# Two score products of the latents' attention A on half of TensorE's rows each, from one tensor of keys

## The chip, the cores and the metric

The kernel runs on all 8 cores of one Trainium2 chip (two dies of four cores). The time is device microseconds of the slowest core, from its first to its last instruction with what lies around it. Every core runs the same program on its own share of the tokens.

## What is computed

A trunk of two layers for two groups of requests: prompt tokens (context) and latent tokens (samples). Layer 0 has two attentions side by side, A (grouped queries, 8 heads of 64, 2 heads of keys) and B (latent attention, 96 = 64 + 32 per head); layer 1 has a windowed attention; each layer ends in a gated convolution FFN. The change is in A of the latents:

```python
def even_mixer(h, w_in, g_qn, g_kn, ..., rope, ctx):
    q_a, k_a, v_a, cq, ckv, kpe = jnp.split(h @ w_in, SPLIT_E, axis=-1)
    q_a = rmsnorm(q_a.reshape(B, T, N_HEADS_A, HEAD_DIM), g_qn)   # 8 heads of 64
    k_a = rmsnorm(k_a.reshape(B, T, N_KV_A, HEAD_DIM), g_kn)      # 2 heads of 64
    ...
    k_all = jnp.concatenate([k_a, ctx[0]], axis=1)                # 2048 own + 512 context
    o_a = dense_attention_blocked(q_a, k_all, v_all, HEAD_DIM ** -0.5)
    ...
def softmax_attend(q, k, v, scale, ...):
    s = jnp.einsum('bqhgd,bthd->bhgqt', q, k) * scale
    p = jax.nn.softmax(s, axis=-1)
    return jnp.einsum('bhgqt,bthd->bqhgd', p, v)
```

## The kernel before

Activations lie transposed: features on the 128 partitions, tokens along the free dimension. A core computes 772 latent queries (its 512 and a halo) against all 2560 keys. KaT holds the keys of attention A: the first head of keys ("half" 0) on partitions 0 to 63, the second (half 1) on 64 to 127. QaT[:, m] holds a pair of query heads in the same way, one on each half, so that half's scores are a contraction over 64 partitions.

Before the change both score products contract over all 128 partitions, and each is given keys in which the other half is zero. KaZ is a second tensor: its upper partitions are copied from KaT by a DMA on SP's queue (L1583, kvb_sync), its lower ones set to zero by POOL (L1593, kvb_pool); once the copy has landed (semaphore ld_kaz), POOL sets KaT's own upper partitions to zero (L1598). kaz_set counts the two memsets, and the first unit waits for both. The same function of POOL sets the columns of ones in Vb (L1595), from which the sum of a row of the softmax comes as part of the product with V.

These set-up instructions lie beside the projection of the keys and values of attention B: TensorE's products at L1543 and L1550, with the results cast to KbT by ScalarE and VectorE (L1563, L1573) and to Vb by both (L1555).

Then comes pair_attention with 16 units in a row: units 0 to 7 are attention A (four pairs of heads, two pieces of 386 queries each), units 8 to 15 attention B. A unit has 20 tiles of 128 keys. The order of TensorE's work is written out by at_tensor: for tile t the two score products (L943, one for each half, into two neighbouring banks of PSUM), then, three tiles late (lag=3), the two products of tile t-3 with V (L927, function pv), and in some tiles a piece of the modulation behind them (mod_part, L357: four products with 2 columns; three blocks of four pieces in units 0 to 3, from tile 6 on in unit 0, and two blocks in units 4 to 7). Three pairs of banks take turns for the scores (slots=3), and one pair accumulates the result. ScalarE (at_scalar) waits for a tile's scores, makes one exponential of both halves (L979, 128x772) into one of five pt buffers, and so frees the pair of banks. At the end of a unit VectorE (copy_out) copies the two accumulators out (L1017), which lets TensorE start the next unit's first product with V, and then normalises (L1025 to L1028). Beside unit 5 VectorE also makes eight pieces of h2p (h2_part, L1648 and L1651), which stand in its queue ahead of that unit's copies.

The function that builds the tiles is latent_units:

```python
tiles = [(128, [(half, k(m, half, t), q(m, half, a, b), 0, b - a) for half in range(2)], 0, b - a, None)
         for t in range(nkt)]
```

and attention A gives it k and q as they stand in the diff. The prompt's attention (prompt_units, 512 tokens in two sequences) is built from the same helper with other slices: its attention A takes partitions 64*half to 64*half + 64 of Kap and Qap, four products of 256 columns for each tile, and its attention B 96 partitions.

Of the kernel before, what the change touches and what calls it, by code (L numbers as in the profile page):

```python
# [8 lines left out]
BF16 = mybir.dt.bfloat16  # L9
# [18 lines left out]
NK0 = NFULL + NCTX  # L28
# [9 lines left out]
def cdiv(a, b):  # L38
    return (a + b - 1) // b
# [134 lines left out]
def build_program():  # L174
    nc = bass.Bass("TRN2", target_bir_lowering=False)
    T, V, A, G, Y = nc.tensor, nc.vector, nc.scalar, nc.gpsimd, nc.sync
# [42 lines left out]
    with st:  # L219
        sigs = {}  # L220

        def sig(name):
            sigs[name] = Sig(st.enter_context(nc.semaphore(name)))
            return sigs[name]

        mem = Mem(nc, cdiv(nc.sbuf_base, 64) * 64, 16512 + 212800)
# [60 lines left out]
        rp_g, rp_done = sig("rp_g"), sig("rp_done")  # L287
        p_kb, p_cb, p_kpe, p_vb = sig("p_kb"), sig("p_cb"), sig("p_kpe"), sig("p_vb")
        s_pe, s_qb, s_kpe, s_ones = sig("s_pe"), sig("s_qb"), sig("s_kpe"), sig("s_ones")
# [7 lines left out]
                                                                  sig("ff_c3"), sig("ff_silu"), sig("ff_s"), sig("ff_act"))  # L297
        y_done = sig("y_done")
        pad_set = sig("pad_set")
        ld_kaz, kaz_set = sig("ld_kaz"), sig("kaz_set")  # L300
        cp_acc, cp_sum = sig("cp_acc"), sig("cp_sum")
        h2_mul, h2_done = sig("h2_mul"), sig("h2_done")

# [248 lines left out]
        for ci in range(2):  # L552
            a, b, kb = CHUNKS[ci]
# [17 lines left out]
        for ci in range(2):  # L571
            a, b, kb = CHUNKS[ci]
# [516 lines left out]
        def prompt_units(npair, q, k, v, scale, out, ready, sink=lambda m: None):  # L1089

            units = []
            for m in range(npair):
# [3 lines left out]
                      for half in range(2) for s_ in range(2) for kt in range(2)]  # L1096
# [4 lines left out]
        units = prompt_units(4, lambda m, half, a, b: Qap[64 * half:64 * half + 64, m, a:b],  # L1101
                             lambda m, half, a, b: Kap[64 * half:64 * half + 64, a:b],
                             lambda m, t, half: Vap[:, t, 64 * half:64 * half + 128], SC_A, lambda m: OTp[:, m, :],
                             lambda m: [(hq[m].empty, hq[m].done), (p_kb.sem, 1), (p_vb.sem, 2)])
# [9 lines left out]
        for ci in range(2):  # L1114
            a, b, kb = CHUNKS[ci]
# [80 lines left out]
        KaT = mem.alloc("KaT", [NK0], BF16)  # L1196
        QaT = mem.alloc("QaT", [4, TS], BF16)
        ckvn = mem.alloc("ckvn", [2, NK0], BF16)
        kpeT = mem.alloc("kpeT", [NK0], BF16)
        QbT = mem.alloc("QbT", [8, TS], BF16)  # L1200
# [319 lines left out]
        mem.free("rs0", "rs1", "rs2", "tm0", "tm1", "tm2", "sqt0", "sqt1", "sqt2", "sqt3", "rst0", "rst1", "rst2")  # L1520
        wa = [mem.alloc("wa%d" % i, [8, 256], BF16, top=True) for i in range(3)]
        KbT = [mem.alloc("KbT0", [2, NK0], BF16)]
        KaZ = mem.alloc("KaZ", [NK0], BF16, top=True)
        KbT += [mem.alloc("KbT%d" % i, [2, NK0], BF16) for i in range(1, 3)]
        Vb = mem.alloc("Vb", [NK0 // 128, 4, 192], BF16)
        KbT.append(mem.alloc("KbT3", [2, NK0], BF16))
# [51 lines left out]
        def kvb_sync():  # L1578

            Y.wait_ge(s_kpe.sem, s_kpe.n)  # L1580
            Y.wait_ge(ld_ctx.sem, ld_ctx.n)
            Y.wait_ge(s_at["c1"].empty, s_at["c1"].done)
            Y.dma_start(out=KaZ[64:128, :], in_=KaT[64:128, :]).then_inc(ld_kaz.sem, ld_kaz.dma())  # L1583
            for h in range(8):
                Y.dma_start(out=kb(h)[64:96, :], in_=kpeT[64:96, :]).then_inc(ld_kpe.sem, ld_kpe.dma())

        def kvb_pool():
            G.wait_ge(rp_done.sem, rp_done.n)
            G.wait_ge(s_kpe.sem, s_kpe.n)
            for k in range(12, 15):  # L1590
                mod_load(k)
            G.wait_ge(s_at["c1"].empty, s_at["c1"].done)
            G.memset(KaZ[0:64, :], 0.0).then_inc(kaz_set.sem, kaz_set.one())  # L1593
            G.wait_ge(kaz_set.sem, 1)
            G.memset(Vb[:, :, :, 64:128], 1.0).then_inc(s_ones.sem, s_ones.one())  # L1595
            G.wait_ge(s_ones.sem, s_ones.n)
            G.wait_ge(ld_kaz.sem, 16)
            G.memset(KaT[64:128, :], 0.0).then_inc(kaz_set.sem, kaz_set.one())  # L1598

        V.wait_ge(s_at["c1"].empty, s_at["c1"].done)  # L1600
        A.wait_ge(s_at["c1"].empty, s_at["c1"].done)
# [7 lines left out]
        tmx = mem.alloc("tmx", [512], F32)  # L1609
# [8 lines left out]
        def latent_units(q, k, v, scale, out):  # L1618
            units = []
            for m in range(4):  # L1620
                for (a, b) in nchunks(TS):
                    tiles = [(128, [(half, k(m, half, t), q(m, half, a, b), 0, b - a) for half in range(2)], 0, b - a, None)
                             for t in range(nkt)]
                    units.append(dict(scale=scale, w=b - a, tiles=tiles, pv=full_pv(nkt, lambda t, half: v(m, t, half), b - a),
                                      out=out(m, a, b), ready=[]))
            return units

        units = latent_units(lambda m, half, a, b: QaT[:, m, a:b],
                             lambda m, half, t: (KaT, KaZ)[half][:, t * 128:(t + 1) * 128],
                             lambda m, t, half: Va[:, t, 64 * half:64 * half + 128], SC_A, lambda m, a, b: OTs[:, m, a:b])  # L1630
        units += latent_units(lambda m, half, a, b: QbT[0:96, 2 * m + half, a:b],
                              lambda m, half, t: kb(2 * m + half)[0:96, t * 128:(t + 1) * 128],
                              lambda m, t, half: Vb[:, t, m, 64 * half:64 * half + 128], SC_B, lambda m, a, b: OTs[:, 4 + m, a:b])
        units[0]["ready"] = [(rp_done.sem, rp_done.n), (s_ones.sem, s_ones.n), (kaz_set.sem, 2)]
        units[8]["ready"] = [(hkb[-1][3].empty, hkb[-1][3].done), (hvb[-2].empty, hvb[-2].done), (hvb[-1].empty, hvb[-1].done),
                             (ld_kpe.sem, ld_kpe.n), (s_qb.sem, s_qb.n)]
        todo = list(range(12, 48))
# [29 lines left out]
        again = []  # L1667
        pair_attention(units, False, lag=3, npt=5, beside=beside, pad=8, late=late, slots=3)
        woute = again[0]
        mem.free("wa0", "wa1", "wa2", "KaZ", "tmx", "QbT", "KbT0", "KbT1", "KbT2", "KbT3", "Vb")  # L1670


        sqr[:] = [mem.alloc("sqr%d" % i, [512], BF16) for i in range(4)]
# [416 lines left out]
        units = []  # L2090
        for m in range(8):
            for a, b in qcs:
# [3 lines left out]
                for j in range(NK1T):  # L2096
                    lo, hi = max(a, K1T * j - 256), min(b, K1T * j + K1T)
                    if lo < hi:
# [4 lines left out]
                       for i, (v_, t, nk) in enumerate(vs) for half in range(2)]  # L2103
                units.append(dict(scale=SC_C, w=b - a, tiles=tl, pv=pvs, out=OTs[:, m, a:b], sink=(m, m + 8), one=True, pool=True,
                                  ready=[(rp_done.sem, rp_done.n), (sv[1].empty, sv[1].done), (c_t.sem, 1), (ld_ctx1.sem, ld_ctx1.n)]))
# [363 lines left out]
```

## Time and profile before

| what | us |
|---|---|
| median of 3 runs (lowest, highest) | 1356.53 (1356.48, 1356.64) |
| the profiled execution | 1357.14 |
| its span, slowest core (4) | 1356.1 |
| its span, fastest core (1) | 1347.0 |
| busy: TensorE products, ScalarE, VectorE, POOL (core 4) | 1161.6, 779.9, 719.9, 118.2 |
| share of the chain that ended last: TensorE, VectorE, ScalarE | 72%, 10%, 6% |
| score products of the whole kernel on that chain (L943) | 9% |

PE stands for TensorE's products and PEld for its weight loads, DVE for VectorE, ACT for ScalarE, POOL for GpSimd, SP for SyncE. Products are pipelined: a row's duration reaches from a product's start to its modelled end, so the distance of two starts is what one costs in a stream, and the busy times of two groups overlap. The granted clock is a share of full speed. Where a timeline row stands for several instructions (x4), its time goes from the first start to the last end.

### The profile page before, as it was taken

The page shows a single profiled execution, that of the slowest core. Times are in us where ns is not written, and L with a number is a line of the kernel's source. Part 1 is how long each engine was busy: PE and PEld are TensorE (multiplying, and loading weights), DVE is VectorE, ACT ScalarE, POOL GpSimd, SP SyncE. Part 2 cuts the span into 40 slices and gives each one's busy share as a digit, 9 for nine tenths or more (in the row PEclk, how much of TensorE's full clock was granted, in tenths as well). Part 3 has the DMA queues.
Part 4 walks back from the last instruction along what each step waited for, and adds up shares of the span by engine and source line. Part 5 has one row for each costly group of instructions (what it writes and reads, how often), then busy time and mean ns, then how long its engine had stood idle before and what let it go on. Part 6 is the DMA issues. An engine that isn't in the chain of part 4 may idle for free.

```text
span 1356.1 us, 24741 instructions; the slowest of 8 cores (1347.0 to 1356.1 us)
## 1 busy us (share of the span) xinstructions
PE 1161.6 (86%) x7414; PEld 654.7 (48%) x7479; DVE 719.9 (53%) x1276; ACT 779.9 (58%) x1310; POOL 118.2 (9%) x187
## 2 busy tenths in 40 slices
PE   2677778689889999899999999988678999898995
PEld 1333344235545555445555555546444554547862
DVE  0368455562463433467666621176666888437742
ACT  2466557659988999564343311177676666334421
POOL 1040000030000000000000000000001121101100
PEclk8787888789999999999999999989898999999998
DMA  9992302245533743254333062650102565808911
GB/s 180 190 193 58 80 16 71 86 96 93 95 64 63 125 78 64 36 102 79 63 63 63 17 116 48 105 109 2 27 18 46 95 94 94 144 1 168 156 21 62
DMA packets 31851, 111.23 MB, mean 82 GB/s; under 512 B 5104, under 2 KB 8592, under 8 KB 30448
## 3 DMA queue, kind: packets, MB, share of 16 engines
q0 software_dynamic: 22752, 86.29, 38.1%
q1 hardware_dynamic: 8976, 23.35, 5.6%
q8 instruction: 71, 1.16, 0.3%
q14 instruction: 52, 0.43, 0.1%
HBM read 188.44 MB, written 5.83 MB: 143 GB/s over the span
## 4 chain that ended last, share of the span: by engine, by line
PE 72%; DVE 10%; issue 7%; ACT 6%; DMA 3%; POOL 0%; DVEq 0%; ACTq 0%; POOLq 0%
PE ps L1762 18%; PE ps L1838 12%; PE ps L927 9%; PE ps L943 9%; PE ps L2158 5%; PE ps L1269 4%; PE ps L1180 3%; DMA wkv<-w_kv 3%; PE ps L621 2%; PE ps L1939 1%; PE ps L450 1%; PE ps L1240 1%; ACT pt L979 1%; DVE ot L1017 1%; PE ps L2003 1%
## 5 line engine op out<-in xcount | busy, mean ns | idle before, releaser
L979 ACT ACTIVATE pt<-ps 128x772 bf16<-128x772 f32 (+7 forms) x480 | 320.2, 754 | 61.5 <-PE ps L943 59.4
L1762 PE MATMUL ps<-h2s,wup 128*128 128x387 bf16 (+3 forms) x1408 | 199.0, 301 | 5.1 <-DMA wup<-w_up_r 2.2
L1762 PEld LDWEIGHTS ps<-h2s,wup 128*128 128x128 bf16 x1408 | 136.8, 97 | 66.4 <-issue 7.2
L1775 ACT ACTIVATE ct<-ps,consts 128x386 f32<-128x386 f32 (+2 forms) x110 | 71.3, 649 | 138.0 <-PE ps L1762 99.8
L1800 DVE SCALAR_TENSOR_TENSOR ct<-ps,consts,ct 128x256 f32<-128x256 f32 (+3 forms) x110 | 64.9, 590 | 72.1 <-ACT ct L1775 72.1
L1838 PE MATMUL ps<-actT,wdn 128*128 128x386 bf16 (+1 forms) x520 | 97.5, 343 | 0.4
L1017 DVE COPY ot<-ps 128x394 f32<-128x394 f32 x32 | 16.7, 563 | 146.6 <-PE ps L927 146.6
L2158 PE MATMUL ps<-h2p,wup 128*128 128x512 bf16 x337 | 88.4, 388 | 5.1 <-DVE ct L2180 3.6
L443 ACT ACTIVATE sqr<-xTs 128x386 bf16<-128x386 f32 (+2 forms) x56 | 28.3, 510 | 111.9 <-DVE xTs L1151 111.9
L1151 DVE SCALAR_TENSOR_TENSOR xTs<-ps,mod,xTs 128x386 f32<-128x386 f32 (+2 forms) x56 | 33.4, 599 | 105.6 <-PE ps L1838 81.3
L927 PE MATMUL ps<-pt,Va 128*128 128x386 bf16 (+1 forms) x320 | 79.9, 332 | 10.2 <-DVE ot L1017 9.1
L927 PE MATMUL ps<-pt,Vb 128*128 128x386 bf16 (+1 forms) x320 | 78.3, 326 | 9.1 <-DVE ot L1017 8.7
L1762 PE MATMUL ps<-h2p,wup 128*128 128x512 bf16 x334 | 77.6, 379 | 1.1 <-issue 0.2
L943 PE MATMUL ps<-QbT,KbT 96*128 96x386 bf16 x320 | 78.1, 325 | 0.3 <-issue 0.2
L1838 PEld LDWEIGHTS ps<-actT,wdn 128*128 128x128 bf16 x528 | 51.2, 97 | 44.4
L450 PE MATMUL ps<-sqr,onesb 128*128 128x512 bf16 (+3 forms) x119 | 42.4, 366 | 35.2 <-ACT sqr L443 33.9
L1803 DVE SCALAR_TENSOR_TENSOR ct<-ps,consts,ct 128x256 f32<-128x256 f32 (+3 forms) x110 | 65.0, 591 | 11.5
L443 ACT ACTIVATE sqr<-xTp 128x512 bf16<-128x512 f32 x40 | 24.2, 625 | 80.4 <-DVE xTp L1151 73.0
L1684 POOL DMA_DIRECT2D wup<-w_up_r x66 | 35.7, 543 | 383.0 <-PE ps L1762 266.3
L1780 ACT ACTIVATE ct<-ct 128x386 f32<-128x386 f32 (+2 forms) x110 | 54.1, 492 | 7.2 <-DVE ct L1803 7.0
L1762 PEld LDWEIGHTS ps<-h2p,wup 128*128 128x128 bf16 x352 | 34.3, 98 | 39.7 <-issue 0.2
L943 PE MATMUL ps<-QaT,KaT 128*128 128x386 bf16 x160 | 52.5, 328 | 0.7 <-ACT Vb L1555 0.4
(267 smaller groups left out, 2014.9 us busy)
## 6 DMA issues: line engine op xcount, KB each, us to landing
wup<-w_up_r POOLq DMA_DIRECT2D x66, 512.0 KB, 6.3
wa<-w_mod POOLq DMA_DIRECT2D x36, 512.0 KB, 5.7
wdn<-w_down_r POOLq DMA_DIRECT2D x8, 704.0 KB, 7.5
wdx<-w_down_r POOLq DMA_DIRECT2D x8, 704.0 KB, 14.1
wm<-w_mod POOLq DMA_DIRECT2D x8, 512.0 KB, 15.5
woute<-w_out_e POOLq DMA_DIRECT2D x2, 2048.0 KB, 24.1
xTs<-xc SPq DMA_DIRECT2D x2, 1544.0 KB, 25.4
wino<-w_in_o POOLq DMA_DIRECT2D x1, 2560.0 KB, 18.9
```

The source lines that it names most:

```text
L450: T.matmul(banks[N.h.b][:, 0:N.n], onesb[:], sqr[g % 4][:, 0:N.n], start=(c == 0), stop=(c == 7)).then_inc(n_mm.sem, n_mm.one())
L927: ins = T.matmul(banks[un["acc"][half].b][:, c0:c1], v_, pt[(un["t0"] + tt) % npt][:nk, half, c0:c1], start=first, stop=last_)
L943: ins = T.matmul(banks[h.b + half][:nk, c0:c1], k_, q_, start=True, stop=True)
L979: A.activation(pt[t % npt][:nk, :, a:b], ps[:nk, h.b:h.b + 2, a:b], AF.Exp, scale=un["scale"]).then_inc(h.empty, 1)
L1269: ins = T.matmul(banks[h.b][0:rows, 0:n], w[:, kc, c0:c0 + rows], hsrc[:, kc, hoff:hoff + n], start=(kc == 0), stop=(kc == 7))
L1762: ins = T.matmul(banks[h.b][:, 0:c1 - c0], wup[q % 4][:, kc, w0:w0 + 128], U["h"][:, kc, c0:c1], start=(kc == 0), stop=(kc == 7))
L1775: A.activation(ct[i % 4][:, 0:v1 - v0], banks[hg.b][:, s_:s_ + v1 - v0], AF.Identity, bias=cb[:, jj:jj + 1], scale=cw[:, jj, 1:2]).then_in ...
L1780: A.activation(ct[(i - 1) % 4][:, 0:v1 - v0], ct[(i - 1) % 4][:, 0:v1 - v0], AF.Silu).then_inc(ff_silu.sem, ff_silu.one())
L1800: V.scalar_tensor_tensor(c_[:, :, lo:n], lg, cw[:, jj, 0:1], c_[:, :, lo:n], ALU.mult, ALU.add).then_inc(own_dve.sem, own_dve.one())
L1803: V.scalar_tensor_tensor(c_[:, :, 0:hi], rg, cw[:, jj, 2:3], c_[:, :, 0:hi], ALU.mult, ALU.add).then_inc(ff_c2.sem, ff_c2.one())
L1838: ins = T.matmul(banks[h.b][:, 0:ch["n"]], w[:, jj, :], ch["act"][:, jj, ch["off"]:ch["off"] + ch["n"]], start=(jj == 0), stop=(jj == NJ - 1))
L2158: ins = T.matmul(banks[h.b], wup[q % 4][:, kc, 128 * what:128 * what + 128], h2p[:, kc, :], start=(kc == 0), stop=(kc == 7))
```

## The change

For attention A of the latents each half's score product is given 64 partitions of QaT and of KaT, partitions 0 to 63 for half 0 and 64 to 127 for half 1, in place of all 128 with zeros in the other half. KaZ, its copy, both memsets and their semaphores are gone. The products' columns, banks and order, the exponentials and the products with V are as before, and so is attention B.

```diff
--- before.py
+++ after.py
@@ -297,7 +297,6 @@
                                                                   sig("ff_c3"), sig("ff_silu"), sig("ff_s"), sig("ff_act"))
         y_done = sig("y_done")
         pad_set = sig("pad_set")
-        ld_kaz, kaz_set = sig("ld_kaz"), sig("kaz_set")
         cp_acc, cp_sum = sig("cp_acc"), sig("cp_sum")
         h2_mul, h2_done = sig("h2_mul"), sig("h2_done")
 
@@ -1520,7 +1519,6 @@
         mem.free("rs0", "rs1", "rs2", "tm0", "tm1", "tm2", "sqt0", "sqt1", "sqt2", "sqt3", "rst0", "rst1", "rst2")
         wa = [mem.alloc("wa%d" % i, [8, 256], BF16, top=True) for i in range(3)]
         KbT = [mem.alloc("KbT0", [2, NK0], BF16)]
-        KaZ = mem.alloc("KaZ", [NK0], BF16, top=True)
         KbT += [mem.alloc("KbT%d" % i, [2, NK0], BF16) for i in range(1, 3)]
         Vb = mem.alloc("Vb", [NK0 // 128, 4, 192], BF16)
         KbT.append(mem.alloc("KbT3", [2, NK0], BF16))
@@ -1580,7 +1578,6 @@
             Y.wait_ge(s_kpe.sem, s_kpe.n)
             Y.wait_ge(ld_ctx.sem, ld_ctx.n)
             Y.wait_ge(s_at["c1"].empty, s_at["c1"].done)
-            Y.dma_start(out=KaZ[64:128, :], in_=KaT[64:128, :]).then_inc(ld_kaz.sem, ld_kaz.dma())
             for h in range(8):
                 Y.dma_start(out=kb(h)[64:96, :], in_=kpeT[64:96, :]).then_inc(ld_kpe.sem, ld_kpe.dma())
 
@@ -1590,12 +1587,7 @@
             for k in range(12, 15):
                 mod_load(k)
             G.wait_ge(s_at["c1"].empty, s_at["c1"].done)
-            G.memset(KaZ[0:64, :], 0.0).then_inc(kaz_set.sem, kaz_set.one())
-            G.wait_ge(kaz_set.sem, 1)
             G.memset(Vb[:, :, :, 64:128], 1.0).then_inc(s_ones.sem, s_ones.one())
-            G.wait_ge(s_ones.sem, s_ones.n)
-            G.wait_ge(ld_kaz.sem, 16)
-            G.memset(KaT[64:128, :], 0.0).then_inc(kaz_set.sem, kaz_set.one())
 
         V.wait_ge(s_at["c1"].empty, s_at["c1"].done)
         A.wait_ge(s_at["c1"].empty, s_at["c1"].done)
@@ -1625,13 +1617,13 @@
                                       out=out(m, a, b), ready=[]))
             return units
 
-        units = latent_units(lambda m, half, a, b: QaT[:, m, a:b],
-                             lambda m, half, t: (KaT, KaZ)[half][:, t * 128:(t + 1) * 128],
+        units = latent_units(lambda m, half, a, b: QaT[64 * half:64 * half + 64, m, a:b],
+                             lambda m, half, t: KaT[64 * half:64 * half + 64, t * 128:(t + 1) * 128],
                              lambda m, t, half: Va[:, t, 64 * half:64 * half + 128], SC_A, lambda m, a, b: OTs[:, m, a:b])
         units += latent_units(lambda m, half, a, b: QbT[0:96, 2 * m + half, a:b],
                               lambda m, half, t: kb(2 * m + half)[0:96, t * 128:(t + 1) * 128],
                               lambda m, t, half: Vb[:, t, m, 64 * half:64 * half + 128], SC_B, lambda m, a, b: OTs[:, 4 + m, a:b])
-        units[0]["ready"] = [(rp_done.sem, rp_done.n), (s_ones.sem, s_ones.n), (kaz_set.sem, 2)]
+        units[0]["ready"] = [(rp_done.sem, rp_done.n), (s_ones.sem, s_ones.n)]
         units[8]["ready"] = [(hkb[-1][3].empty, hkb[-1][3].done), (hvb[-2].empty, hvb[-2].done), (hvb[-1].empty, hvb[-1].done),
                              (ld_kpe.sem, ld_kpe.n), (s_qb.sem, s_qb.n)]
         todo = list(range(12, 48))
@@ -1667,7 +1659,7 @@
         again = []
         pair_attention(units, False, lag=3, npt=5, beside=beside, pad=8, late=late, slots=3)
         woute = again[0]
-        mem.free("wa0", "wa1", "wa2", "KaZ", "tmx", "QbT", "KbT0", "KbT1", "KbT2", "KbT3", "Vb")
+        mem.free("wa0", "wa1", "wa2", "tmx", "QbT", "KbT0", "KbT1", "KbT2", "KbT3", "Vb")
 
 
         sqr[:] = [mem.alloc("sqr%d" % i, [512], BF16) for i in range(4)]
```

On TensorE, in unit 0 (a tile with V products and the first with a piece of the modulation; ps are banks, wa is a block of w_mod). Before:

```order
L927 MATMUL ps<-pt_3508,Va 128x386 [waits empty2]
L927 MATMUL ps<-pt_3508,Va 128x386
L943 MATMUL ps<-QaT,KaT 128x386 [waits empty4]
L943 MATMUL ps<-QaT,KaZ 128x386
L927 MATMUL ps<-pt_3504,Va 128x386 [waits empty4]
L927 MATMUL ps<-pt_3504,Va 128x386
L943 MATMUL ps<-QaT,KaT 128x386 [waits empty0]
L943 MATMUL ps<-QaT,KaZ 128x386
L927 MATMUL ps<-pt_3505,Va 128x386 [waits empty0]
```

With the change:

```order
L926 MATMUL ps<-pt_3501,Va 128x386 [waits empty2]
L926 MATMUL ps<-pt_3501,Va 128x386
L942 MATMUL ps<-QaT,KaT 128x386 [waits empty4]
L942 MATMUL ps<-QaT,KaT 128x386
L926 MATMUL ps<-pt_3497,Va 128x386 [waits empty4]
L926 MATMUL ps<-pt_3497,Va 128x386
L942 MATMUL ps<-QaT,KaT 128x386 [waits empty0]
L942 MATMUL ps<-QaT,KaT 128x386
L926 MATMUL ps<-pt_3498,Va 128x386 [waits empty0]
```

Nothing has moved: both score products of a tile now read KaT, where the second one read KaZ. Lines below the removed one are one or more numbers lower.

On POOL, between the loads of the modulation's weights (wa) ahead of the attention. Before:

```order
L344 DMA wa_3214<-w_mod 128x2048 [waits rp_done,s_kpe,mod_mm]
L344 DMA wa_3215<-w_mod 128x2048 [waits mod_mm]
L344 DMA wa_3216<-w_mod 128x2048 [waits mod_mm]
L1593 MEMSET KaZ 64x2560 [waits empty5]
L1595 MEMSET Vb 128x80x64 [waits kaz_set]
L1598 MEMSET KaT 64x2560 [waits s_ones,ld_kaz]
L344 DMA wa_3214<-w_mod 128x2048 [waits full2,ld_kpe,rp_done,mod_mm]
```

With the change:

```order
L343 DMA wa_3214<-w_mod 128x2048 [waits rp_done,s_kpe,mod_mm]
L343 DMA wa_3215<-w_mod 128x2048 [waits mod_mm]
L343 DMA wa_3216<-w_mod 128x2048 [waits mod_mm]
L1590 MEMSET Vb 128x80x64 [waits empty5]
L343 DMA wa_3214<-w_mod 128x2048 [waits full2,ld_kpe,rp_done,mod_mm]
```

Two memsets and the wait for the copy (ld_kaz) are gone; Vb's memset stands first and takes over the wait for the keys (empty5).

On SP, the copies to the keys of attention B. Before:

```order
L1583 DMA KaZ<-KaT 64x2560 [waits s_kpe,ld_ctx,empty5]
L1585 DMA KbT_3217<-kpeT 32x2560 x2
L1585 DMA KbT_3219<-kpeT 32x2560 x2
L1585 DMA KbT_3220<-kpeT 32x2560 x2
L1585 DMA KbT_3222<-kpeT 32x2560 x2
```

With the change:

```order
L1582 DMA KbT_3217<-kpeT 32x2560 [waits s_kpe,ld_ctx,empty5]
L1582 DMA KbT_3217<-kpeT 32x2560
L1582 DMA KbT_3218<-kpeT 32x2560 x2
L1582 DMA KbT_3219<-kpeT 32x2560 x2
L1582 DMA KbT_3221<-kpeT 32x2560 x2
```

The copy to KaZ is gone and the eight copies of kpeT stand first.

## Rows read from the trace of the kernel before

**Rows 1.** The spans and clocks of the cores.

```profile
core 4: 1356.1 us, clock 0.938
```

**Rows 2.** Windows, core 4: us; busy time and count of PE, PEld, DVE, ACT, POOL; clock; DMA share; GB/s.

```profile
323.00:339.00 16.00, 14.88 (x133) 9.12 (x131) 5.82 (x10) 14.88 (x22) 2.10 (x4) 1.00 0.89 158
403.00:419.00 16.00, 14.12 (x97) 8.00 (x98) 6.53 (x13) 10.54 (x15) 1.06 (x2) 0.79 0.36 67
```

**Rows 3.** Groups of 307 to 434 us, core 4: count | busy us, mean ns | idle before.

```profile
L979 ACT ACTIVATE pt<-ps 128x772 bf16<-128x772 f32 x158 | 115.4, 843 | 11.8 <-PE ps L943 10.6 <-PE ps L927 1.1
L927 PE MATMUL ps<-pt,Va 128*128 128x386 bf16 (+1 forms) x312 | 78.0, 332 | 10.2 <-DVE ot L1017 9.1 <-ACT pt L979 1.1
L943 PE MATMUL ps<-QaT,KaZ 128*128 128x386 bf16 x159 | 52.4, 330 | 0.0
...
L1648 DVE SCALAR_TENSOR_TENSOR tmx<-xTp,gm,rsp 128x512 f32<-128x512 f32 x8 | 6.0, 752 | 0.8
```

**Rows 4.** Timeline around the end of a unit: start us, us, engine, line, operation [idle before].

```profile
322.95 0.33 PE L943 MATMUL ps<-QaT,KaT 128*128 128x386 bf16 x1
...
323.28 0.49 PE L927 MATMUL ps<-pt,Va 128*128 128x386 bf16 x2
...
323.61 0.33 PE L943 MATMUL ps<-QaT,KaT 128*128 128x386 bf16 x1
...
323.88 1.04 DVE L1017 COPY ot<-ps 128x394 f32<-128x394 f32 x2 [15.97 <-PE ps L927]
...
325.21 0.50 PE L927 MATMUL ps<-pt,Va 128*128 128x394 bf16 x2 [1.12 <-ACT pt L979]
```

**Rows 5.** Timeline, tiles with a piece of the modulation.

```profile
320.05 0.32 PE L943 MATMUL ps<-QaT,KaT 128*128 128x386 bf16 x1
...
320.69 0.24 PE L357 MATMUL ps<-siluc,wa 128*128 128x2 bf16 x4
...
320.80 0.32 PE L943 MATMUL ps<-QaT,KaT 128*128 128x386 bf16 x1
```

**Rows 6.** Timeline of ScalarE, the stage's first exponentials.

```profile
307.96 6.46 ACT L979 ACTIVATE pt<-ps 128x772 bf16<-128x772 f32 x9 [0.73 <-PE ps L943]
```

**Rows 7.** Timeline of the set-up and the first score.

```profile
296.11 2.23 POOL L1598 MEMSET KaT<- 64x2560 bf16 x1 [1.77 <-DMA KaZ<-KaT]
...
307.38 0.32 PE L943 MATMUL ps<-QaT,KaT 128*128 128x386 bf16 x1 [0.39 <-ACT Vb L1555]
```

**Rows 8.** Timeline of TensorE in the prompt's attention, core 5.

```profile
90.50 0.61 PE L943 MATMUL ps<-Qap,Kap 64*128 64x256 bf16 x4
91.05 0.40 PE L927 MATMUL ps<-pt,Vap 128*128 128x256 bf16 x1
...
91.92 1.01 PE L927 MATMUL ps<-pt,Vap 128*128 128x256 bf16 x7
92.86 0.40 PE L943 MATMUL ps<-Qap,Kap 64*128 64x256 bf16 x4
93.77 0.27 PE L927 MATMUL ps<-pt,Vap 128*128 128x256 bf16 x1 [0.51 <-DVE tm L1064]
94.00 0.40 PE L943 MATMUL ps<-Qap,Kap 64*128 64x256 bf16 x4
94.33 0.94 PE L927 MATMUL ps<-pt,Vap 128*128 128x256 bf16 x7
96.13 0.60 PE L943 MATMUL ps<-Qbp,Kbp 96*128 96x256 bf16 x4 [0.86 <-ACT pt L979]
```

**Rows 9.** Timeline of TensorE between units 5 and 6, core 4.

```profile
404.88 0.81 PE L927 MATMUL ps<-pt,Va 128*128 128x394 bf16 x2 [3.31 <-DVE ot L1017]
...
405.64 0.48 PE L943 MATMUL ps<-QaT,KaT 128*128 128x386 bf16 x1
...
411.08 0.32 PE L943 MATMUL ps<-QaT,KaT 128*128 128x386 bf16 x1
```

**Rows 10.** Windows, the prompt's attention, core 4.

```profile
106.00:112.00 6.00, 3.38 (x25) 2.19 (x26) 5.43 (x8) 4.54 (x7) 0.00 (x0) 1.00 0.00 1
```

## The prediction

> **What bounds the kernel now.** I read the spans and clocks of the cores first. The profiled execution took 1357.14 us, 0.6 us above the median of the runs (1356.53); its slowest core is core 4 with 1356.1 us [rows 1]. All steps below are on core 4 unless another is named. TensorE is busy in 14.9 of every 16 us here and the work behind the attention needs its output, so what the attention gains or loses I carry to the end in full [rows 2].
>
> Next, the groups of instructions of the 127 us in which the first eight units run (307 to 434 us) [rows 3]. A tile of this stage is two score products, one exponential over both, and two products with V. Two engines are almost equal here: ScalarE with 115 us busy, TensorE with 52 us for the scores from KaZ, as much for those from KaT, and 78 us for V (these overlap, so their sum says little). So the question is which of the two sets the pace of a tile, and the timeline answers it.
>
> TensorE's pace, by starts: a score product begins at 322.95, the product with V at 323.28, the next tile's score at 323.61 [rows 4]. Four products in 0.65 us, 0.163 each, with no gap. Where a piece of the modulation (four products with 2 columns) stands behind the tile, the period is 0.75 (320.05 to 320.80) [rows 5]. ScalarE's own pace is seen where it has a backlog: nine exponentials in 6.46 us, each 0.84 long [rows 3, 6]; (6.46 - 0.84)/8 = 0.70 per tile. So a tile with modulation runs at TensorE's 0.75, and a plain one at TensorE's 0.65 until ScalarE, which loses 0.05 per tile, has used up the slack of three score buffers; that takes about eight tiles. Then it is ScalarE's 0.70. Between units TensorE waits for VectorE's two copies: 1.6 us from the last score at 323.61 to 325.21, of which ScalarE and TensorE can use little [rows 4]. TensorE is the bound for most of the stage, ScalarE is close behind.
>
> **The change, part by part.**
>
> *The set-up.* A memset of KaZ, one of KaT's upper rows (ends at 298.3) and a copy of KaT's upper rows by DMA leave the POOL and SP queues. The first score starts at 307.38 and was released by ScalarE's last cast of Vb, 9 us after the last memset [rows 7]. Nothing: the cover is the projection of keys and values, which TensorE, VectorE and ScalarE run in these 20 us. The eight DMAs behind the copy on SP start a little sooner; their data is first read at unit 8. No wait is added anywhere.
>
> *The score products.* They keep their 386 columns but use 64 rows each. Does a half-height pair run side by side? The prompt's attention already does this with 64-row products of 256 columns. At the full clock four of them take 0.40 us, where one product alone takes 0.27 [rows 8]: from first to last start 0.13. Four 96-row products take 0.60, so 0.33 from first to last start, three full streams of 0.11 [rows 8]. So 64-row products run two at a time, with some 0.01 us between them. At 386 columns one stream of 0.163 us per tile goes away: over 160 tiles 26 us of TensorE's streams.
>
> *The price of going between 64 and 128 rows.* This is what the same rows show next. On core 5 seven V products (128 rows) run from 91.92 and take 1.01 in all, the last of them 0.27, so it starts at 92.66; the 64-row scores follow at 92.86, 0.20 later, where a stream is 0.11. Back again: four scores from 94.00, 0.40 long, last start 94.13; V at 94.33, again 0.20 [rows 8]. Each crossing costs 0.10 us less a hundredth: the next kind starts 0.07 before the end of the last product instead of right behind its stream. In the changed loop every tile crosses twice, because scores and V alternate.
>
> Plain tile: 0.65 - 0.163 + 0.01 + 2 x 0.10 = 0.70, so **+0.045**. Equal to ScalarE's pace, so ScalarE no longer falls behind.
>
> Tile with modulation: the last 2-column product starts about 0.025 before the score and is 0.163 long. If the crossing waits until 0.07 before its end, the score is 0.07 later than now; leaving the scores costs 0.10: 0.753 - 0.163 + 0.01 + 0.07 + 0.10 = 0.77, so **+0.02**. No row shows a crossing behind so short a product; the other value is 0.10 on top of the stream, +0.05. I take +0.02, since both directions in [rows 8] fit "0.07 before the end". The Trainium skill, TensorEngine Tiling (Array Packing), Tiling Modes, Key Properties, says that a change of the tiling mode, unlike a change of tile, drains TensorE. Both rows agree with that; read as a full drain to the modelled end it would add 0.07 per crossing and make the sum some 24 us, which the 0.20 us spacing excludes.
>
> *The sum.* Per unit one tile's scores lie in the wait for VectorE's copies and cost nothing, so 19 of 20 count.
> - Unit 0: ScalarE has the backlog for its first half; the second half has 12 tiles with modulation and 2 plain: +0.3.
> - Units 1 to 3: 12 x 0.02 + 7 x 0.045 = 0.55 each, +1.7.
> - Units 4, 6, 7: 8 x 0.02 + 8 x 0.045 = 0.5 each (the last plain tiles already run at ScalarE's 0.70), +1.5.
> - Unit 5: VectorE has eight more pieces of work beside it and releases the accumulators only then: TensorE stands 3.31 us [rows 3, 9]; half a microsecond more of TensorE lies within that wait: 0.
> - Behind that wait the clock is granted at half, 1.2 GHz, for four tiles (elsewhere in the stage it is 1.00, which is 2.4 GHz) [rows 2, 9]. There a stream is 0.32; a crossing is 0.14, as in the prompt's attention at that clock (scores from 90.50, 0.61 long with 0.40 for one, so the last starts at 90.71; V follows at 91.05, 0.35 later where a stream is 0.21) [rows 8]. So a tile gets about 0.07 shorter: -0.3.
>
> Together **+3.2 us**: 1357.14 + 3.2 = 1360.3 for a profiled execution, 1359.7 for the median. What a measurement of this kernel can tell from no change is about 0.2%, or 2.7 us; the forecast lies just outside it.
>
> The unknown is the crossing. One row is dearer: after a single V product at 93.77 the scores start at 94.00, 0.23, so 0.12 for the crossing [rows 8]. With 0.12 both ways and 0.05 to 0.06 on tiles with modulation, plain tiles are at +0.09, and the sum is 1.2 + 3 x 1.4 + 3 x 1.3 - 0.3 = +9. The other end is a crossing that costs nothing: see C.
>
> **Rivals.**
>
> A (0.50): the forecast, +3.2, with +1.5 to +5 as its own spread; about a third of it lies within 2.7.
>
> B (0.20): the clock holds between units 5 and 6. The wait of 3.31 us there shrinks by what unit 5 grows, to about 2.8. Now the clock is at half from 404.88: four tiles from 405.64 to 411.08 take 5.44 instead of 3.01, and the pair before them 0.2 more [rows 9], 2.6 us in all. If the shorter idle time keeps the clock, +3.2 + 0.3 - 2.6 = +0.9, 1357.4. Against it: the wait stays by far the longest in the stage.
>
> C (0.08), the other side: the crossings cost nothing here, because 386 columns and a full queue hide them. TensorE needs 0.49 and 0.59 per tile, ScalarE's 0.70 is the pace. Units 1 to 3: 19 x 0.695 = 13.2 for 13.6, -0.4 each; unit 0 about -0.5; units 4, 6 and 7 about -0.2 each; the four tiles at half the clock a stream of 0.32 each, -1.3: together -3.6, 1352.9. That is all there is to gain, as ScalarE's exponentials don't shrink. Any gain begins where a crossing costs under 0.075, the whole of it is reached near 0.04. The Trainium skill, TensorEngine Tiling, Theoretical Speedup, gives up to 2x where the contraction is at most 64, and by that rule alone this is the outcome. The spacing in [rows 8] speaks against it, at the full clock and in both directions.
>
> D (0.12): the dear crossing, +6 to +9, up to 1366. The crossing of 0.23 in [rows 8] may be TensorE's sequencer, which has three waits per tile here too.
>
> E (0.07): the clock. Per tile TensorE's array is now filled 0.49 us of 0.70 instead of all the time, and each unit still ends in a wait of over 1 us. If that is enough to drop the clock at each boundary, seven times 2.6 is +18, 1377. Against it: in the prompt's attention TensorE is busy 3.38 of 6 us and the granted clock is 1.00 [rows 10].
>
> F (0.03): the pairs don't run side by side (the second score waits for the first one's release), and the crossings come on top: +0.2 on 152 tiles, +30, 1387.
>
> **How the numbers follow.** Likeliest is A, 1359.7. Below its spread lie B at 1357.4 and C at 1352.9, above it D. I leave out most of C, E and F: low 1355, high 1366. Slower by over 0.2%: two thirds of A, D, E, F = 0.33 + 0.12 + 0.07 + 0.03 = 0.55. Faster by over 0.2% (below 1353.8): most of C, 0.07. The rest, 0.38, is within 0.2%.
>
> **What would show it.** The two scores of a tile start 0.01 us apart, V 0.26 later, and from the second V to the next score it is 0.26; a plain tile's period is 0.70 and one with modulation 0.77. The exponentials stay at 0.70. The wait before unit 6 is under 3.3 us; whether the clock falls behind it decides between A and B. The first score still follows ScalarE's cast of Vb. Wrong would be: a plain tile's period at 0.65 or less, pairs 0.16 apart, or a clock under 1.00 at other boundaries.

## The result

| | median us | runs | to the kernel before, interval 95% |
|---|---|---|---|
| before | 1356.53 | 5 | |
| the change | 1362.56 (1360.24 to 1363.79) | 5 | 1.0042 (1.0027 to 1.0057) |
| the change, a second time (e9) | 1361.84 (1358.84 to 1363.11) | 5 | 1.0040 (1.0027 to 1.0052) |

The change is slower, by 5.7 us at the ratio: 0.42%, small but clear of the noise, and the same again in e9. The forecast was 3.2 us more, with a range from 1355 to 1366. In some executions, whatever the kernel, one die shows a lower granted clock and takes some per cent longer; the ratios leave these out. The change's profiled execution took 1361.24 us, with a span of 1360.2 us on core 5; the rows below are of that core.

First the groups of instructions of 304 to 439 us, the counterpart of [rows 3] (count | busy us, mean ns | idle before):

```profile
L978 ACT ACTIVATE pt<-ps 128x772 bf16<-128x772 f32 x162 | 120.4, 826 | 14.3 <-PE ps L942 12.7 <-PE ps L926 1.7
L926 PE MATMUL ps<-pt,Va 128*128 128x386 bf16 (+1 forms) x319 | 82.5, 341 | 10.1 <-ACT pt L978 5.9 <-DVE ot L1016 4.1
L942 PE MATMUL ps<-QaT,KaT 64*128 64x386 bf16 x320 | 55.0, 341 | 0.9 <-ACT Vb L1553 0.4 <-DVE Vb L1553 0.3 <-ACT pt L978 0.2
```

ScalarE's exponentials are the same ones (158 to 162 lie in the window). The scores' busy time has halved, from 52 us twice to 55 us once, so the pairs do run side by side. The idle time in front of ScalarE went from 11.8 us in 127 to 14.3 us in 135, most of it ended by TensorE's scores. So the halved scores did not free TensorE. The timeline shows why, first a tile with modulation, then plain ones:

```profile
347.59 0.34 PE L942 MATMUL ps<-QaT,KaT 64*128 64x386 bf16 x2
...
348.19 0.24 PE L356 MATMUL ps<-siluc,wa 128*128 128x2 bf16 x4
348.37 0.34 PE L942 MATMUL ps<-QaT,KaT 64*128 64x386 bf16 x2
348.63 0.50 PE L926 MATMUL ps<-pt,Va 128*128 128x386 bf16 x2
349.07 0.34 PE L942 MATMUL ps<-QaT,KaT 64*128 64x386 bf16 x2
349.34 0.50 PE L926 MATMUL ps<-pt,Va 128*128 128x386 bf16 x2
349.77 0.34 PE L942 MATMUL ps<-QaT,KaT 64*128 64x386 bf16 x2
```

Two scores now take 0.34 us, one product's length. But from scores to V it is 0.27 us (349.07 to 349.34), from the first V product of a tile to the next scores 0.43, and the plain tile's period is 0.70 (349.07 to 349.77), where it was 0.65 [rows 4]. A tile with modulation takes 0.78 (347.59 to 348.37), where it was 0.75 [rows 5]. The stream that was saved has gone into the two crossings. A plain tile is now level with ScalarE's own 0.70.

What goes on at a crossing shows in the rows of the weight loads (PEld), the kernel before on core 4 and then the change:

```profile
323.12 0.26 PEld L927 LDWEIGHTS ps<-pt,Va 128*128 128x128 bf16 x2
```

```profile
307.26 0.34 PE L942 MATMUL ps<-QaT,KaT 64*128 64x386 bf16 x2
307.53 0.11 PEld L926 LDWEIGHTS ps<-pt,Va 128*128 128x128 bf16 x2 [0.17 <-issue]
```

Before, the weights for the V product at 323.28 begin to load at 323.12, as the last score starts. In the change the load begins at 307.53, in the same hundredth of a microsecond as the V product and 0.10 us behind the end of the scores' stream (307.26 + 0.163). So at a crossing the load is not hidden under the product ahead of it. Whether the 0.10 is a wait until TensorE is nearly empty, or in part the load itself (also 0.10 long), these rows can't separate.

The first V products of units 3 and 4, then those of units 6 and 7 with the scores at half clock between them:

```profile
355.53 0.50 PE L926 MATMUL ps<-pt,Va 128*128 128x394 bf16 x2 [1.20 <-ACT pt L978]
...
371.78 0.50 PE L926 MATMUL ps<-pt,Va 128*128 128x394 bf16 x2 [1.20 <-ACT pt L978]
```

```profile
405.34 0.81 PE L926 MATMUL ps<-pt,Va 128*128 128x394 bf16 x2 [2.86 <-DVE ot L1016]
...
406.17 0.50 PE L942 MATMUL ps<-QaT,KaT 64*128 64x386 bf16 x2
...
407.44 0.50 PE L942 MATMUL ps<-QaT,KaT 64*128 64x386 bf16 x2
...
415.08 0.38 PE L942 MATMUL ps<-QaT,KaT 64*128 64x386 bf16 x2
...
425.10 0.50 PE L926 MATMUL ps<-pt,Va 128*128 128x394 bf16 x2 [1.20 <-ACT pt L978]
```

In the kernel before, core 4, behind the score at 405.64 [rows 9]:

```profile
407.03 0.48 PE L943 MATMUL ps<-QaT,KaT 128*128 128x386 bf16 x1
...
410.42 0.72 PE L927 MATMUL ps<-pt,Va 128*128 128x386 bf16 x2
```

Unit 3 takes 16.25 us instead of 15.58. TensorE's wait ahead of unit 6 is 2.86 us instead of 3.31 [rows 9], and the clock falls all the same. Then a tile takes 1.27 us (406.17 to 407.44), less than the 1.39 of before (405.64 to 407.03), but this goes on until 415.08: half clock for 9.7 us from the unit's first V product on, where it was 5.9 in the kernel before (404.88 to the second V product of the pair at 410.42). Unit 6 takes 19.76 us instead of 18.25.

The first score is at 304.89, released by ScalarE's cast of Vb as before [rows 7]:

```profile
304.89 0.34 PE L942 MATMUL ps<-QaT,KaT 64*128 64x386 bf16 x2 [0.39 <-ACT Vb L1553]
```

From here to the first score of attention B the stage takes 132.4 us (to 437.30) on core 5, and 132.4 to 132.6 on all cores, instead of 127.4 to 127.8. That is 4.8 us of the change's cost. One more lies behind attention B, from the first product of the output projection to the first of the FFN. Core 3 of the kernel before and core 5 of the change:

```profile
556.15 4.08 PE L1180 MATMUL ps<-OTs,woute 128*128 128x386 bf16 x24
564.08 0.48 PE L450 MATMUL ps<-sqr,onesb 128*128 128x386 bf16 x1 [3.86 <-ACT sqr L443]
...
567.25 1.53 PE L1180 MATMUL ps<-OTs,woute 128*128 128x386 bf16 x8
...
586.84 1.46 PE L1762 MATMUL ps<-h2p,wup 128*128 128x512 bf16 x6
```

```profile
562.46 4.08 PE L1179 MATMUL ps<-OTs,woute 128*128 128x386 bf16 x24
570.39 0.48 PE L449 MATMUL ps<-sqr,onesb 128*128 128x386 bf16 x1 [3.85 <-ACT sqr L442]
...
573.56 2.49 PE L1179 MATMUL ps<-OTs,woute 128*128 128x386 bf16 x8
...
594.12 2.10 PE L1754 MATMUL ps<-h2p,wup 128*128 128x512 bf16 x9
```

30.7 us became 31.7 (30.6 to 30.9 and 31.6 to 31.9 over the cores). The work is the same, and so is the wait for ScalarE in it, 3.86 and 3.85 us. Behind that wait the clock is at half in both; eight products at 573.56 still are (2.49 us), which in the kernel before run at full clock (1.53).

### The profile page after: what moved, and what is told of

Its sections match the earlier page's. It is cut to its first block, busy times and chain, and to the rows that moved or that the text cites. A ratio compares the mean times of both kernels' runs of the same rounds, so it can differ in the third digit from the quotient of the medians.

```text
span 1360.2 us, 24799 instructions; the slowest of 8 cores (1352.9 to 1360.2 us)
## 1 busy us (share of the span) xinstructions
PE 1171.5 (86%) x7479; PEld 641.1 (47%) x7479; DVE 720.0 (53%) x1276; ACT 783.1 (58%) x1310; POOL 113.7 (8%) x185
## 4 chain that ended last, share of the span: by engine, by line
PE 69%; DVE 10%; ACT 9%; issue 7%; DMA 3%; POOL 0%; ACTq 0%; DVEq 0%; POOLq 0%
PE ps L1754 18%; PE ps L1830 12%; PE ps L926 8%; PE ps L942 7%; PE ps L2150 5%; ACT pt L978 5%; PE ps L1268 4%; PE ps L1179 3%; DMA wkv<-w_kv 3%; PE ps L620 2%; PE ps L1931 1%; PE ps L449 1%; PE ps L1239 1%; PE ps L1995 1%; ACT sqr L442 1%
## 5 line engine op out<-in xcount | busy, mean ns | idle before, releaser
L2150 PE MATMUL ps<-h2p,wup 128*128 128x512 bf16 x352 | 91.2, 388 | 3.8 <-DVE ct L2172 2.8
L1754 PE MATMUL ps<-h2p,wup 128*128 128x512 bf16 x352 | 79.1, 379 | 0.0
L942 PE MATMUL ps<-QaT,KaT 64*128 64x386 bf16 x320 | 55.0, 341 | 0.9 <-ACT Vb L1553 0.4
```

Of the source, the lines that this page charges most:

```text
L942: ins = T.matmul(banks[h.b + half][:nk, c0:c1], k_, q_, start=True, stop=True)
L1754: ins = T.matmul(banks[h.b][:, 0:c1 - c0], wup[q % 4][:, kc, w0:w0 + 128], U["h"][:, kc, c0:c1], start=(kc == 0), stop=(kc == 7))
L2150: ins = T.matmul(banks[h.b], wup[q % 4][:, kc, 128 * what:128 * what + 128], h2p[:, kc, :], start=(kc == 0), stop=(kc == 7))
```

## The experiments

Two theories stood after the result. **Crossings:** each change between 64-row and 128-row products costs 0.10 us, twice per tile. **Clock:** the rest, and perhaps most, comes from a tile that keeps TensorE less filled, so that the granted clock is back later behind unit 5. In the expectations "the stage" reaches from the first score to the last V product, 1.8 us more than above. e5 and e6 gave times too uncertain to use, so they were repeated as e11 and e10; of e7 and e8 only the traces are read. The ratios are to the kernel before on the same chip, whose median was 1355.71 beside e1 to e4 and 1356.11 beside e9 to e11.

| | edit | median us | ratio to before (interval) | stage to attention B, us |
|---|---|---|---|---|
| e2 | before, VectorE's pieces spread | 1351.59 | 0.9967 (0.9954 to 0.9980) | 122.6 to 122.8 |
| e1 | change, VectorE's pieces spread | 1355.43 | 1.0002 (0.9993 to 1.0011) | 127.0 to 127.1 |
| e3 | change, tiles in groups of two | 1359.42 | 1.0026 (1.0015 to 1.0037) | 127.6 to 129.7 |
| e4 | both | 1358.15 | 1.0011 (1.0001 to 1.0021) | 126.0 to 129.1 |
| e11 | set-up alone | 1355.58 | 0.9996 (0.9987 to 1.0006) | 127.6 to 127.7 |
| e10 | change, unit 6 on 128 rows | 1357.76 | 1.0012 (1.0001 to 1.0022) | 129.4 to 130.8 |
| e5 | as e11 | 1373.79 | 1.0021 (0.9923 to 1.0120) | 127.6 to 127.7 on cores 0 to 3 |
| e6 | as e10 | 1378.58 | 1.0078 (0.9758 to 1.0399) | 129.4 to 129.5 |

### The wait behind unit 5 taken away (e1, e2)

```diff
-            if u == 5 and ti % 2 == 1 and ti < 16:
-                h2_part(ti // 2)
+            if u in (5, 6) and ti % 2 == 1 and ti < 8:
+                h2_part(4 * (u - 5) + ti // 2)
```

> The change, with VectorE's eight pieces of h2p in two groups of four beside units 5 and 6 instead of all beside unit 5, so that TensorE no longer stands about 3 us between units 5 and 6. Theory (the change pays for crossings everywhere, and for a longer stretch at half clock behind that one wait): no half clock in the stage, units 5 and 6 at 15.95 us like unit 4, the stage from first score to last V product 134.3 - 1.6 - 3.9 = 128.8 us, the time 5.5 us under the change's. Rival (the half-height tiles let the clock fall by themselves): half clock appears in unit 6 or elsewhere again, and less than 3 us comes back.

> The same move of VectorE's pieces in the kernel before. Theory: units 5 and 6 at 15.35 us like unit 4, the stage 129.4 - 2.2 - 2.7 = 124.5 us, the time about 1351.6. Its distance to e1 is the price of the crossings alone, 4 to 4.5 us; if the rival is right (what the change costs is mostly clock) the distance is under 2 us.

Both came as the theory had it. In e1 the first V products of units 5, 6 and 7 (core 3):

```profile
390.22 0.49 PE L926 MATMUL ps<-pt,Va 128*128 128x394 bf16 x2 [1.20 <-ACT pt L978]
...
406.17 0.50 PE L926 MATMUL ps<-pt,Va 128*128 128x394 bf16 x2 [1.20 <-ACT pt L978]
...
422.27 0.50 PE L926 MATMUL ps<-pt,Va 128*128 128x394 bf16 x2 [1.35 <-ACT pt L978]
```

Unit 5 takes 15.95 us, unit 6 16.10, and the clock of the whole stage is 1.00:

```profile
304.00:434.00 130.00, 120.43 (x966) 54.08 (x964) 54.53 (x98) 119.84 (x163) 10.56 (x20) 1.00 0.53 82
```

Without the half clock the change costs 4.4 us in the stage and 3.8 in the time (1355.43 against 1351.59). So the crossings alone are the larger part, and the clock is not needed for the sign. Set against these two, the half clock makes unit 6 longer by 3.8 us in the change (19.76 to 19.93 for 15.94 to 16.10) and by 2.5 to 2.8 in the kernel before (17.88 to 18.34 for 15.34 to 15.50). e2 is the fastest kernel of the study; it is the kernel before with its wait removed, and has nothing of the change.

### Half as many crossings (e3, e4)

```diff
-                    if t >= lag:
-                        pv(t - lag)
+                    if slots == 3 and u < 8:
+                        if t % 2 == 1:
+                            for q in (t - 1 - lag, t - lag):
+                                if q >= 0:
+                                    pv(q)
+                    elif t >= lag:
+                        pv(t - lag)
```

> The change, in units 0 to 7 with the scores of two tiles together and then the V products of two tiles, so half as many crossings for the same products. Theory (0.10 us per crossing): TensorE needs 0.60 us for a plain tile and 0.68 for one with modulation, ScalarE's 0.695 sets the pace, units 1 to 3 take 15.15 instead of 16.25 us, the stage about 129 us, the time about 1357. Rival (the loss is per product, not per crossing): units 1 to 3 stay at 16.25 and the time at the change's.

> Both edits on the change: grouped scores and spread VectorE pieces. Theory: every unit near 15.15 us, no half clock, the stage about 122 us, the time about 1350, faster than both kernels and 1 to 2 us under e2. If grouping opens gaps that let the clock fall, slower than e2.

The first half of the theory holds, the time does not. Units 1 to 3 of e4 take 15.61 us on core 4 instead of 16.25: with half the crossings the loss is gone, as it would not be if it hung on the products. But 15.15 was expected. Two tiles with modulation take 1.41 us, twice ScalarE's 0.70, and the wait between units is 1.47 us instead of 1.20, since no scores lie in it any more. And then, in e4, on core 4:

```profile
399.78 0.72 PE L942 MATMUL ps<-QaT,KaT 64*128 64x386 bf16 x4
...
402.40 0.50 PE L926 MATMUL ps<-pt,Va 128*128 128x394 bf16 x2 [1.47 <-DVE ot L1021]
...
402.91 0.82 PE L942 MATMUL ps<-QaT,KaT 64*128 64x386 bf16 x4
...
405.26 0.82 PE L942 MATMUL ps<-QaT,KaT 64*128 64x386 bf16 x4
...
407.10 0.50 PE L942 MATMUL ps<-QaT,KaT 64*128 64x386 bf16 x4
```

```profile
390.00:402.00 12.00, 10.71 (x79) 4.52 (x76) 7.36 (x13) 12.00 (x18) 1.06 (x2) 1.00 0.54 89
402.00:408.00 6.00, 5.60 (x49) 2.73 (x50) 5.32 (x11) 3.47 (x6) 0.53 (x1) 0.72 0.02 4
```

The wait at 402.40 is the ordinary one between units, 1.47 us. Four scores at 402.91 take 0.82 instead of 0.50: the clock has fallen, for 3.4 us, and the unit takes 16.98 us. Core 4 has this in units 6 and 7, the others in two to four units, unit 4 the most often. e3 has it too, on five of its eight cores. In the kernel before and in the change the ordinary waits of this stage, 1.07 to 1.36 us, never lowered the clock. This is rival E of the prediction. The two things that differ are the wait, a little longer, and the tile: from 389 to 400 us, ahead of the wait, TensorE is busy for 10.82 of 11 us, against 11.00 of 11 in the kernel before and in the change (390 to 401 us). Which of them matters is not shown. The gain of grouping was spent there.

### The set-up alone (e5, e11)

```diff
-        units = latent_units(lambda m, half, a, b: QaT[64 * half:64 * half + 64, m, a:b],
-                             lambda m, half, t: KaT[64 * half:64 * half + 64, t * 128:(t + 1) * 128],
+        units = latent_units(lambda m, half, a, b: QaT[:, m, a:b],
+                             lambda m, half, t: KaT[:, t * 128:(t + 1) * 128],
```

> The set-up half of the change alone: no KaZ, no copy, no memsets of KaZ and KaT, but both score products of a tile again on all 128 rows of KaT and QaT. It leaves the zeroing out, so each score is the sum over both heads of keys; the instructions on TensorE, ScalarE and VectorE are those of the kernel before. Theory (the set-up work was covered): the same time as before within 0.15%, the stage 129.4 us, half clock for four tiles behind unit 5. Rival (the two memsets, the copy or the wait had been worth something): 1 to 2 us faster than before.

> e5 once more for its time. Its trace showed the stage at 129.4 to 129.5 us on the undisturbed die, so the time of the kernel before within 0.15%.

0.9996 with an interval that holds 1, and the stage at the kernel before's length: the two memsets, the copy and the wait were covered, as costed.

### Unit 6 back on 128 rows (e6, e10)

```diff
+        for ti, (nk, parts, a, b, mask) in enumerate(units[6]["tiles"]):
+            units[6]["tiles"][ti] = (nk, [(half, KaT[:, ti * 128:(ti + 1) * 128], QaT[:, 3, nchunks(TS)[0][0]:nchunks(TS)[0][1]], c0, c1)
+                                          for (half, k_, q_, c0, c1) in parts], a, b, mask)
```

> The change, with unit 6 alone back to 128-row scores (from KaT as it is, so that unit's scores are sums over both heads of keys). Unit 6 is the one that runs at half clock. Theory (the clock comes back later in the change because a tile with half-height pairs and crossings keeps TensorE less filled): the clock is back after about 6 us as in the kernel before, unit 6 takes 18.0 us instead of 19.8 to 19.9, the time 1.5 to 2 us under the change's. Rival (it comes back later because of when the wait happens to lie): half clock for over 9 us again, unit 6 longer than 19.8, since at half clock a 128-row tile is the dearer one.

> e6 once more for its time, since the runs beside it were disturbed. Its trace showed the stage at 131.3 us, so 3.0 us under e9 if nothing behind it changes: 1358.5 to 1360. If the clock behind the stage takes it back, no difference to e9.

Core 3 of e10, from unit 6's first V product:

```profile
407.42 0.82 PE L926 MATMUL ps<-pt,Va 128*128 128x394 bf16 x2 [2.92 <-DVE ot L1016]
...
410.78 0.49 PE L942 MATMUL ps<-QaT,KaT 128*128 128x386 bf16 x2
...
424.32 0.50 PE L926 MATMUL ps<-pt,Va 128*128 128x394 bf16 x2 [1.35 <-DVE ot L1016]
```

The clock falls behind the same wait (2.92 us) and is back at 410.78 at the latest, after 3 us instead of 9.7. Unit 6 takes 16.90 us; I had expected 18.0. Everything up to the wait is the change's, so half-height pairs with their crossings in the unit prolong the half clock. They don't fix its length alone: one core of e10 (core 6) and one of e9 (core 1) have it for 6.8 us by the granted clock, where the seven others have 3.4 in e10 and 10.2 in e9. On both the clock fell 0.3 to 0.4 us sooner after the first score than on the others. And in e3, where the pairs come in groups of two, cores 0, 4 and 5 have 6.8 us and core 3 has 3.4, behind waits of 3.43 to 3.44 us.

The stage is 3.1 us shorter. Of that about half a microsecond is unit 6's own crossings (16.10 in e1 for 15.50 in e2), the rest the clock. The time is 4.1 us shorter (1357.76 against 1361.84 on the same chip), a little more than the 1358.5 to 1360 expected; on seven cores the output projection's stretch fell to 29.1 to 29.3 us, with the clock at 1.00 throughout. That e10 also undercuts the 5.9 us of the kernel before, with the same products in unit 6, I can't explain; the wait is 0.4 us shorter in e10.

### The pairs on the same rows (e7)

```diff
-        units = latent_units(lambda m, half, a, b: QaT[64 * half:64 * half + 64, m, a:b],
-                             lambda m, half, t: KaT[64 * half:64 * half + 64, t * 128:(t + 1) * 128],
+        units = latent_units(lambda m, half, a, b: QaT[0:64, m, a:b],
+                             lambda m, half, t: KaT[0:64, t * 128:(t + 1) * 128],
```

> The change, with both halves' scores taken from rows 0 to 63 of QaT and KaT (so the second half's scores are the first's): the crossings stay, running side by side goes. Theory: the second score starts 0.163 us after the first, a plain tile takes 0.86 and one with modulation 0.93, units 1 to 3 take 19.1 us instead of 16.25, the stage about 154 us, the time about 20 us over the change's. If pairs on different rows had not been side by side, no difference.

Up to 404 us it does what was expected (two scores take 0.50 us instead of 0.34, units 1 to 3 19.3 us, a plain tile 0.86). Then, on core 3:

```profile
402.59 0.50 PE L926 MATMUL ps<-pt,Va 128*128 128x394 bf16 x2 [1.04 <-ACT pt L978]
...
404.04 0.50 PE L942 MATMUL ps<-QaT,KaT 64*128 64x386 bf16 x2
404.47 0.83 PE L926 MATMUL ps<-pt,Va 128*128 128x386 bf16 x2
...
405.31 0.82 PE L942 MATMUL ps<-QaT,KaT 64*128 64x386 bf16 x2
```

```profile
390.00:402.00 12.00, 11.55 (x58) 3.17 (x56) 0.70 (x2) 11.16 (x15) 0.53 (x1) 1.00 0.41 77
410.00:493.00 83.00, 81.42 (x290) 21.09 (x289) 19.48 (x33) 43.08 (x54) 2.64 (x5) 0.50 0.22 37
```

Half clock begins at 404.47, 1.9 us after the wait between units 4 and 5. That wait is an ordinary one of 1.04 us, shorter than those that left the clock alone in the kernel before; up to it TensorE has no idle time (11.55 of 12 us busy, the rest is the wait). The clock then stays at half for 88.7 us, in which TensorE is busy 98%, and is back 3 us after the first 96-row score of attention B. The profiled execution took 1414.49 us. All eight cores fall in unit 5, and the stage to the last V product takes 189 us instead of the 154 expected; of that only the half clock was not foreseen.

### Four crossings (e8)

```diff
+                    steps = pv_steps(t - lag) if slots == 3 and u < 8 and t >= lag and ti > 3 else None
                     for (half, k_, q_, c0, c1) in parts:
                         ins = T.matmul(banks[h.b + half][:nk, c0:c1], k_, q_, start=True, stop=True)
+                        if steps is not None and half == 0:
+                            next(steps)
```

(pv_steps is pv as a generator that stops behind each of its two products.)

> The change, with TensorE's order in tiles 4 to 19 of units 0 to 7 score, V, score, V instead of score, score, V, V: four crossings per tile and no pairs. Theory (0.10 us per crossing, 0.163 per stream, nothing else): 4 x 0.163 + 4 x 0.10 = 1.05 us for a plain tile, 5.6 us more per unit, the stage about 177 us and the time about 1405. If a crossing's price were paid once per tile (by whatever follows it), about 0.85 and 1382.

At full clock, core 3:

```profile
340.91 0.33 PE L948 MATMUL ps<-QaT,KaT 64*128 64x386 bf16 x1
341.18 0.34 PE L930 MATMUL ps<-pt,Va 128*128 128x386 bf16 x1
341.44 0.33 PE L948 MATMUL ps<-QaT,KaT 64*128 64x386 bf16 x1
341.71 0.34 PE L930 MATMUL ps<-pt,Va 128*128 128x386 bf16 x1
...
342.06 0.33 PE L948 MATMUL ps<-QaT,KaT 64*128 64x386 bf16 x1
```

```profile
360.00:550.00 190.00, 184.66 (x645) 54.23 (x644) 39.34 (x67) 89.59 (x111) 6.86 (x13) 0.50 0.23 39
```

A product of either height starts 0.27 us behind one of the other: 0.163 of stream and 0.10 to 0.11 of crossing, four times per tile. The plain tile takes 1.07 us (1.05 expected), one with modulation 1.15. The price is per crossing. The rest of the stage is again at half clock, from 356 us on, at 97% busy. On core 0 this begins only at 418 us, and on core 7 it ends at 446 us, and the same products then run at 1.00 up to 494. On every core of e7 and e8 the clock falls 1.3 to 2.6 us after the wait between two units, which is 1.04 to 1.21 us there. From the first score to the last V product it is 212 to 250 us instead of the 177 expected, again by the half clock. The profiled execution took 1479.20 us.

### The change once more (e9)

> The change as it is, beside the two below on the same chip. 1361 to 1363 us, the stage 134.3 us, half clock for 9 to 10 us behind unit 5.

1361.84 us. On seven cores the stage and the half clock are those of the first trace. On core 1 the half clock is 6.8 us instead of 10.2, unit 6 takes 18.32 us, the stage 131.0, and the stretch of the output projection 30.5 instead of 31.7.

## Why the prediction was right, and where its sum was not

- **Which engine bounds, and that the pairs run side by side:** right. Two scores 0.34 us together; e7 shows what the pairing is worth, 0.16 us per tile.
- **The crossing at 0.10:** right, from the prompt's rows at another width. Plain tile 0.70 as forecast; tile with modulation 0.78 for 0.77. e8 has the same price four times per tile, e3 and e4 lose part of it with half the crossings. The Trainium skill, TensorEngine Tiling (Array Packing), Tiling Modes, Key Properties, has the rule that a change of tiling mode drains TensorE. The rows agree with it, though the next product starts 0.07 us before the modelled end of the last one (349.34 against 349.41).
- **Units 0 to 4 and 7:** forecast 0.3 + 1.7 + 0.5 + 0.5; measured 0.5 (15.74 to 16.18), 3 x 0.67, 0.6 and 0.25. 3.3 us for 3.0.
- **Unit 5:** right, 17.57 to 17.61 both times; its growth went into the wait, which shrank from 3.31 to 2.86.
- **Unit 6 and "the clock is granted at half for four tiles":** this term was mis-sized, and with the wrong sign. I took the stretch as four tiles in both kernels and got -0.3, so +0.2 for the unit. A tile at half clock did get shorter, by 0.12 us where 0.07 was forecast. But the stretch became seven tiles, and the unit +1.5 to +2.1. e10 shows that the unit's half-height pairs with their crossings prolong it. I had weighed the clock only as held or fallen (B and E), never as fallen for longer.
- **Behind the stage:** forecast nothing, measured 1.0 us, at half clock in the output projection. The same stretch took 29.1 to 32.2 us in the other programs on different cores, by how long the half clock lies in it: not at all, 3.4 us or 6.8 us. In e2, one program, it took 29.1 on three cores and 30.8 to 31.0 on five, behind the same wait of 3.86 us. So the same products and the same wait can come out either way, and this microsecond follows from when the stretch begins rather than from its work. What decides it is open.
- **Sum:** 3.2 forecast; 4.8 + 1.0 in the traces, 5.7 in the time. The size was off by the clock, the sign and the steps of the crossings were right.
- **The range:** 5.7 lies above A's own spread of +1.5 to +5 and just under D's +6 to +9. The range held it because D reached that far, and D's mechanism did not happen. That the number fell inside is partly luck.
- **Rivals:** B is out (the clock fell behind a wait of 2.86 us). C is out (a crossing costs 0.10 at 386 columns as well). D is out in its price per crossing. F is out (two scores take 0.34 us). E did not happen in the change but does in e3 and e4.
- **The set-up at nothing:** right (e11).

## What to carry to other kernels

Two half-height products side by side save one stream, but each crossing to or from full-height products takes 0.10 us back, more than half of a 386-column stream. With two crossings per pair nothing is left; putting two pairs together halves their number (units of 15.61 instead of 16.25 us in e4). Read the price from any place of the same trace where the two heights already alternate. And look at the granted clock behind each wait: here it took about a third of the change's cost (1.0 us in unit 6, 1.0 behind the stage), and in e4 the gain of the grouping.

## What was not expected of the hardware

- TensorE stood at half clock (1.2 GHz) for 88.7 us while 98% busy (e7), and for 201 us at 97% on core 3 of e8. The Trainium skill (TensorE: Matmul & The Clock Gate, Why this matters for your kernels) ties a drop in the middle of a kernel to idle gaps between bursts of products. A gap does lie 1.3 to 2.6 us ahead of each of these drops, the wait of 1.04 to 1.21 us between two units. But waits of 1.07 to 1.36 us left the clock at 1.00 in the kernel before and in the change, so the wait alone does not tell. What keeps the clock down afterwards is not shown: it came back 3 us (e7) and 4.3 us (e8, core 3) after the first 96-row scores, but on core 7 of e8 in the middle of the same products.
- Behind a wait ahead of unit 6 of nearly the same length (2.92, 3.31 and 2.86 us) the half clock lasted 3, 5.9 or 9.7 us (e10, before, the change). What runs in it matters, as e10 shows, but is not all.
- A wait of 3.86 us in the output projection did not lower the clock on seven cores of e10 and three of e2, and did on all cores of the kernel before.
- Going from 128-row to 96-row products and back costs nothing that shows: the tiles of attention B take 0.66 us, four streams of 0.163. The kernel before, core 3:

```profile
552.85 0.49 PE L927 MATMUL ps<-pt,Vb 128*128 128x386 bf16 x2
553.17 0.49 PE L943 MATMUL ps<-QbT,KbT 96*128 96x386 bf16 x2
553.51 0.49 PE L927 MATMUL ps<-pt,Vb 128*128 128x386 bf16 x2
```
